# Stick-breaking attention with queries on the partitions, and its running sums by a VectorE scan

## The diff under test

Queries lie on the partitions now, and a head's keys along the columns: 144 keys (16 meta and 128) for the first 128 queries, and 272 for the others, 416 columns for a head. The running sums become one `tensor_tensor_scan` of VectorE over the reversed columns of both heads, where a table of ones and zeros (`going`) keeps the sum at zero up to the mask's edge. VectorE subtracts the sums from z, and ScalarE takes the exponential. TensorE turns the resulting weights back to keys on partitions (`sb_turned`, one step later); VectorE copies the masked diagonal blocks out and ScalarE the others. The products with the triangular and ones matrices and the meta bank are gone.

```diff
 CA = dict(ident=(0, P), ones=(128, P), before=(256, P), headmean=(384, P), iota=(512, E), iota4p8=(544, EG),
           iota4=(548, EG), steps7=(552, 7), rope_cos=(568, 64), rope_sin=(632, 64), fold=(696, EG + E))
 CA_N = 696 + EG + E
-CC = dict(cos=(0, LK), sin=(LK, LK), negtri=(544, P), negones=(672, P), valid=(800, P), invalid=(928, DIAG),
-          decay=(1312, RH * DIAG), decay_meta=(1312 + RH * DIAG, RH * TOK), negtri_meta=(1312 + RH * DIAG + RH * TOK, P))
-CC_N = 1312 + RH * DIAG + RH * TOK + P
+SEG = META + P
+ZW = SEG + LK
+CC = dict(cos=(0, LK), sin=(LK, LK), valid=(544, P), going=(672, 2 * ZW), decay=(672 + 2 * ZW, RH * DIAG),
+          decay_meta=(672 + 2 * ZW + RH * DIAG, RH * TOK))
+CC_N = 672 + 2 * ZW + RH * DIAG + RH * TOK
 
 
...
         gn_tmp = flat(hnrow)[:, 0:TT * RDV]
         sT = tail.take(RH, DIAG)
         sTm = tail.take(RH, TOK)
-        EL = shaped(shared[:, 0:6 * DIAG], 6, DIAG)
+        Lq = shaped(shared[:, 0:4 * ZW], 2, 2, ZW)
+        after = flat(sTm)[:, 0:2 * ZW]
         aT = shaped(shared[:, 6 * DIAG:12 * DIAG], 6, DIAG)
         hnT = shaped(mem[:, at_h2:at_h2 + KD * LK], KD, LK)
         rest = Region(at_h2 + KD * LK, at_rows - at_h2 - KD * LK)
-        Lm, aTm = rest.take(TOK), rest.take(2, TOK)
+        aTm = rest.take(2, TOK)
         late = Region(at_rows, 3 * D + KD * TOK)
...
             return buf[:, 2 * (s % 3):2 * (s % 3) + 2, :]
 
         def z_banks(s):
-            return PS[:, 2 * (s % 2):2 * (s % 2) + 2, 0:DIAG]
+            return PS[:, 2 * (s % 2):2 * (s % 2) + 2, 0:ZW]
+
+        def diag_bank(s):
+            return PS[:, 2 * (s % 2), :]
+
+        def rest_bank(s):
+            return PS[:, 2 * (s % 2) + 1, :]
 
...
 
             for u in range(8):
                 unit_out(u)
+            def turned_rest(s):
+
+                G, lo = s // 2, 64 * (s % 2)
+                a.wait_ge(S["aT_psum"], s + 1)
+                if s >= 3:
+                    a.wait_ge(S["vals_psum"], (s - 3) // 2 + 1)
+                a.activation(pairs_of(aT, s)[:, :, P:TOK], shaped(rest_bank(s)[:, 0:TOK], 2, P), ACT.Copy)
+                a.activation(aTm[lo:lo + 64, G % 2, :], rest_bank(s)[lo:lo + 64, TOK:2 * TOK], ACT.Copy).then_inc(S["aT_rest"], 1)
+
             for s in range(N_STEPS):
                 G, first = s // 2, FIRST_STEP + 3 * s
-                if s % 2 == 0:
-                    a.wait_ge(S["mz_psum"], G + 1)
-                    if G:
-                        a.wait_ge(S["m_psum"], G)
-                    softplus_tail(Lm, PS[:, 4, 0:TOK]).then_inc(S["splm_done"], 1)
                 a.wait_ge(S["z_psum"], s + 1)
-                if s >= 3:
-                    a.wait_ge(S["cum_psum"], s - 2)
-                    a.wait_ge(S["m_psum"], (s - 3) // 2 + 1)
-                softplus_tail(pairs_of(EL, s), z_banks(s)).then_inc(S["spl_done"], 1)
-                for u in (first, first + 1):
-                    if u < FIRST_STEP + 8:
-                        unit_out(u)
+                if s >= 2:
+                    a.wait_ge(S["aT_psum"], s - 1)
+                softplus_tail(Lq[:, s % 2], z_banks(s)).then_inc(S["spl_done"], 1)
+                if first < FIRST_STEP + 8:
+                    unit_out(first)
+                if s:
+                    turned_rest(s - 1)
+                if first + 1 < FIRST_STEP + 8:
+                    unit_out(first + 1)
                 if s == 7:
                     gate_copy(g_v7, "v7", "m7", 1)
                 a.wait_ge(S["arg_done"], s + 1)
-                a.activation(pairs_of(aT, s), pairs_of(aT, s), ACT.Exp).then_inc(S["aT_ready"], 1)
-                if s % 2 == 1:
-                    a.wait_ge(S["argm_done"], G + 1)
-                    a.activation(aTm[:, G % 2, :], aTm[:, G % 2, :], ACT.Exp).then_inc(S["aTm_ready"], 1)
+                a.activation(Lq[:, s % 2], Lq[:, s % 2], ACT.Exp).then_inc(S["a_ready"], 1)
...
             v.wait_ge(S["ld_consts2"], 16)
             for u in range(8, FIRST_STEP):
                 unit_out(u)
+            def turned_diag(s):
+
+                v.wait_ge(S["aT_psum"], s + 1)
+                if s >= 3:
+                    v.wait_ge(S["vals_psum"], (s - 3) // 2 + 1)
+                own = pairs_of(aT, s).rearrange("p i (b n) -> p i b n", n=P)[:, :, 0:3:2]
+                v.tensor_tensor(own, shaped(diag_bank(s), 2, 2, P), K2["valid"].unsqueeze(1).unsqueeze(1).to_broadcast([P, 2, 2, P]), ALU.mult)\
+                    .then_inc(S["aT_diag"], 1)
+
             for s in range(N_STEPS):
                 G, first = s // 2, FIRST_STEP + 3 * s
-                if s % 2 == 0:
-                    v.wait_ge(S["splm_done"], G + 1)
-                    v.scalar_tensor_tensor(Lm, PS[:, 4, 0:TOK], 0.0, Lm, ALU.max, ALU.add).then_inc(S["Lm_ready"], 1)
+                L = Lq[:, s % 2]
                 v.wait_ge(S["spl_done"], s + 1)
-                L = pairs_of(EL, s)
                 v.scalar_tensor_tensor(L, z_banks(s), 0.0, L, ALU.max, ALU.add)
-                v.drain()
-                for o in (0, TOK):
-                    last = v.tensor_tensor(L[:, :, o:o + P], L[:, :, o:o + P], K2["valid"].unsqueeze(1).to_broadcast([P, 2, P]),
-                                           ALU.mult)
-                last.then_inc(S["L_ready"], 1)
                 if s == 3:
                     weight_diff("g", 0, g_diff)
                 if s == 4:
@@ -1506,16 +1520,12 @@
                 for u in (first, first + 1):
                     if FIRST_STEP + 8 <= u < FIRST_GATE:
                         unit_out(u)
-                v.wait_ge(S["cum_psum"], s + 1)
-                if s >= 3:
-                    v.wait_ge(S["vals_psum"], (s - 3) // 2 + 1)
-                v.scalar_tensor_tensor(pairs_of(aT, s), z_banks(s), 0.0, K2["invalid"].unsqueeze(1).to_broadcast([P, 2, DIAG]),
-                                       ALU.min, ALU.add).then_inc(S["arg_done"], 1)
-                if s % 2 == 1:
-                    v.wait_ge(S["m_psum"], G + 1)
-                    if G >= 2:
-                        v.wait_ge(S["vals_psum"], G - 1)
-                    v.tensor_scalar(aTm[:, G % 2, :], PS[:, 4, 0:TOK], 0.0, None, ALU.min).then_inc(S["argm_done"], 1)
+                v.drain()
+                v.tensor_tensor_scan(after, K2["going"], flat(L)[:, ::-1], 0.0, ALU.mult, ALU.add)
+                v.drain()
+                v.tensor_tensor(L, z_banks(s), shaped(after, 2, ZW)[:, ::-1, ::-1], ALU.subtract).then_inc(S["arg_done"], 1)
+                if s:
+                    turned_diag(s - 1)
                 if FIRST_STEP + 8 <= first + 2 < FIRST_GATE:
...
                 if s == 7:
                     v.wait_ge(S["prod_copied"], gate_act["u2", 1])
                     gate_added(gate_part(0, 1, 1), g_u2, "m4", 1)
+            turned_diag(N_STEPS - 1)
 
             for n in range(2 * RH):
...
             def sb_z(s):
 
                 if s >= 2:
-                    pe.wait_ge(S["arg_done"], s - 1)
-                for part, keys, q0 in ((slice(0, TOK), META, 0), (slice(TOK, DIAG), META + P, P)):
+                    pe.wait_ge(S["aT_diag"], s - 1)
+                    pe.wait_ge(S["aT_rest"], s - 1)
+                for t in range(TT):
                     for i in range(2):
                         r = 64 * i
-                        last = mm(PS[:, 2 * (s % 2) + i, part], kR[r:r + 64, s, keys:keys + P], qR[r:r + 64, s, q0:TOK],
-                                  start=q0 == 0, stop=False, skip_group_check=True)
+                        last = mm(PS[:, 2 * (s % 2) + i, SEG * t:SEG * t + SEG + P * t], qR[r:r + 64, s, P * t:P * t + P],
+                                  kR[r:r + 64, s, 0:SEG + P * t], start=t == 0, stop=True, skip_group_check=True)
                 last.then_inc(S["z_psum"], 1)
 
-            def sb_meta_z(G):
-
-                if G:
-                    pe.wait_ge(S["argm_done"], G)
-                for gg in range(4):
-                    h = 4 * G + gg
-                    r, m = 64 * (h % 2), h // 2
-                    last = mm(PS[32 * gg:32 * gg + 32, 4, 0:TOK], kR[r:r + 64, m, 0:32], qR[r:r + 64, m, :],
-                              start=True, stop=False, skip_group_check=True)
-                last.then_inc(S["mz_psum"], 1)
-
-            def sb_cum(s):
-
-                pe.wait_ge(S["L_ready"], s + 1)
-                for i in range(2):
-                    b, L = 2 * (s % 2) + i, EL[:, 2 * (s % 3) + i, :]
-                    mm(PS[:, b, 0:DIAG], K2["negtri"], L, start=False, stop=False, skip_group_check=True)
-                    last = mm(PS[:, b, P:TOK], K2["negones"], L[:, TOK:DIAG], start=False, stop=True, skip_group_check=True)
-                last.then_inc(S["cum_psum"], 1)
-
-            def sb_meta_cum(G):
-
-                pe.wait_ge(S["L_ready"], 2 * G + 2)
-                pe.wait_ge(S["Lm_ready"], G + 1)
-                for q0, part in ((0, slice(0, TOK)), (P, slice(TOK, DIAG))):
-                    for gg in range(4):
```

(57 more changed lines are left out.)

## The program it belongs to

```python
def stick_breaking(q, k, v):
    Lp, d = q.shape[2], q.shape[3]
    scale = d ** -0.5
    outs = []
    for i in range(Lp // CHUNK):
        lk = (i + 1) * CHUNK
        q_blk = q[:, :, i * CHUNK:lk]
        k_pre, v_pre = k[:, :, :lk], v[:, :, :lk]
        z = jnp.einsum('bhtd,bhsd->bhts', q_blk, k_pre) * scale
        t_pos = i * CHUNK + jnp.arange(CHUNK)
        s_pos = jnp.arange(lk)
        valid = (s_pos[None, :] < t_pos[:, None]) & (s_pos[None, :] >= PAD)
        log_not = jnp.where(valid, jax.nn.log_sigmoid(-z), 0.0)
        after = lax.cumsum(log_not, axis=3, reverse=True) - log_not
        a = jnp.where(valid, jnp.exp(jax.nn.log_sigmoid(z) + after), 0.0)
        outs.append(jnp.einsum('bhts,bhse->bhte', a, v_pre))
    return jnp.concatenate(outs, axis=2)
```

## The kernel as it stood

| what | before |
|---|---|
| median of 3 runs | 1563.19 us (1560.93 to 1566.29) |
| the profiled execution | span 1559.2 us; no other time is recorded for it |
| TensorE matmul, busy in the span | 1292.0 us (83%) |
| VectorE, busy in the span | 531.0 us (34%) |
| ScalarE, busy in the span | 195.2 us (13%) |
| one VectorE pass over a step's z (L1486), 128x768 | 958 ns |
| one ScalarE pass over a step's z (L837), 128x768 | 843 ns |

### Its profile

How to read it: one execution, slowest core, us unless ns; L and a number is a source line. 1 busy time by engine, 2 the same in 40 slices (tenths; PEclk the granted TensorE clock), 3 DMA queues, 4 the chain that set the end, 5 groups by cost and what they waited for, 6 DMA issues and landing times.

```text
span 1559.2 us, 25180 instructions
## 1 busy us (share of the span) xinstructions
PE 1292.0 (83%) x11036; PEld 834.0 (53%) x11036; DVE 531.0 (34%) x985; ACT 195.2 (13%) x401; POOL 41.4 (3%) x84
## 2 busy tenths in 40 slices
PE   5999977666676666666666899999999999999998
PEld 4685554333343343333443766458544477688843
DVE  1655521111111111111111312433446463466653
ACT  4214100000000000000000222310011210111100
POOL 1201000000000000000000100000000000000000
PEclk9999999788888888878887999999999999999999
DMA  9979799999999999999999532333244345445541
GB/s 349 354 285 340 327 404 430 431 430 431 431 430 431 432 429 431 431 431 431 431 431 414 218 130 95 127 136 128 104 158 150 108 154 171 134 146 175 176 179 54
DMA packets 85853, 447.37 MB, mean 287 GB/s; under 512 B 3948, under 2 KB 27664, under 8 KB 72096
## 3 DMA queue, kind: packets, MB, share of 16 engines
q1 hardware_dynamic: 83520, 441.20, 70.9%
q10 hardware_dynamic: 1008, 3.74, 0.6%
q0 software_dynamic: 1264, 1.55, 0.4%
HBM read 445.41 MB, written 1.06 MB: 286 GB/s over the span
## 4 chain that ended last, share of the span: by engine, by line
issue 90%; PE 5%; DVE 2%; POOL 1%; POOLq 1%; DVEq 1%; ACT 0%
PE PS L2014 2%; PE PS L1942 2%; POOL mem L589 0%; PE PS L1855 0%; PE PS L2127 0%; DVE mem L1137 0%; DVEq L1128 0%; PE PS L1847 0%; POOL mem L581 0%; DVE mem L1168 0%; POOL mem L642 0%; POOLq L588 0%; DVE mem L1127 0%; PE PS L2003 0%; PE PS L1982 0%
## 5 line engine op out<-in xcount | busy, mean ns | idle before, releaser
L2127 PE MATMUL PS<-mem 128*32 128x192 f32 x4096 | 210.1, 366 | 105.1 <-DMA mem<-in_w_up 73.2
L2127 PEld LDWEIGHTS PS<-mem 128*32 128x32 f32 x4096 | 150.4, 123 | 158.1 <-DMA mem<-in_w_up 83.4
L2140 PE MATMUL PS<-mem 128*32 128x256 f32 x1536 | 139.8, 537 | 97.4 <-DMA mem<-in_w_down 91.1
L2140 PEld LDWEIGHTS PS<-mem 128*32 128x32 f32 x1536 | 63.2, 150 | 167.0 <-DMA mem<-in_w_down 98.5
L2200 PE MATMUL PS<-mem 128*128 128x256 f32 (+1 forms) x392 | 124.1, 472 | 1.4 <-issue 1.4
L2566 PE MATMUL PS<-mem 128*128 128x256 f32 x560 | 122.6, 379 | 0.0
L2182 PE MATMUL PS<-mem 128*128 128x256 f32 (+1 forms) x512 | 115.6, 387 | 0.3 <-DVE mem L1385 0.3
L1311 DVE TENSOR_TENSOR mem<-mem,PS 128x192 f32<-128x192 f32 x32 | 11.3, 354 | 300.5 <-ACT mem L791 300.5
L2566 PEld LDWEIGHTS PS<-mem 128*128 128x128 f32 x560 | 105.6, 190 | 14.2 <-ACT mem L986 0.3
L2182 PEld LDWEIGHTS PS<-mem 128*128 128x128 f32 x512 | 96.8, 190 | 17.5 <-DVE mem L1385 0.6
L2409 PE MATMUL PS<-mem 128*128 128x512 f32 x224 | 98.4, 594 | 0.7 <-ACT mem L907 0.7
(11 more groups left out here) (351 smaller groups left out, 1349.8 us busy)
## 6 DMA issues: line engine op xcount, KB each, us to landing
mem<-in_w_gate SPq DMA_DIRECT2D x32, 3072.0 KB, 38.7
mem<-in_w_up SPq DMA_DIRECT2D x31, 3072.0 KB, 39.3
mem<-in_w_down SPq DMA_DIRECT2D x31, 3072.0 KB, 38.7
mem<-in_w_in SPq DMA_DIRECT2D x26, 2048.0 KB, 7.8
mem<-in_w_mod SPq DMA_DIRECT2D x12, 2048.0 KB, 16.7
mem<-in_w_ffn_in SPq DMA_DIRECT2D x22, 1024.0 KB, 7.1
mem<-in_w_ffn_out SPq DMA_DIRECT2D x5, 2048.0 KB, 7.9
mem<-in_w_ret_out SPq DMA_DIRECT2D x4, 2048.0 KB, 7.9
```

The lines of the kernel that those rows point to most:

```text
L2127: last = mm(PS[32 * gg:32 * gg + 32, 2 * h + 1, 192 * j:192 * j + 192], xTe[:, h, c, :], w[:, o:o + 192], start=c == 0 and j == 0, stop=c ...
L2140: last = mm(PS[32 * gg:32 * gg + 32, 2 * h, 0:256], hTe[:, h, j, :], slots[:, 3 * h + 2, o:o + 256], start=j == 0, stop=j == JE - 1, skip_ ...
```

## On the chip

The kernel now needs 0.59% less time.

The changed kernel takes 1554.02 us (median of 4 runs, 1551.41 to 1557.95), beside 1564.54 us for the kernel before (4 runs, 1560.93 to 1566.29). The ratio is 0.9941 with a 95% interval of 0.9926 to 0.9955: 9.2 us less, between 7.0 and 11.6 us. The profiled execution took 1552.4 us, with a span of 1550.6 us.

What follows compares the result with a forecast made beforehand. TensorE, busy all the time in the 144 us of the eight steps, was taken as the bound. Its 28.7 us removed less 1, 6.6 and 6.4 us added made nearly 15 us less: 1548.5 us, range 1542 to 1557 us.

Steps and rivals of the forecast that it cites:

- TensorE sets the pace, and what leaves it leaves the end: In the 144 us holding the eight steps TensorE is always busy, so time removed there should come off the whole launch.
- The removed products, put at 28.7 us: TensorE's triangular and ones products, 13.1 and 6.1 us, and meta keys' sums and scores, 2.8 + 2.6 + 2.5 + 1.6 us.
- The added work, put at 14.0 us: New TensorE work: 1 us for wider z products, 6.6 us for 48 transposes, 6.4 us for products with 32-column weights.
- the wider scores: The products z on TensorE, 416 columns in place of 384 for a head, were put at 1 us more.
- the turning of the weights: Added on TensorE: 48 transposes at 6.6 us and 32 products with 32-column weights at 6.4 us.
- Nearly no new wait, perhaps 1 us: TensorE would hardly wait anew in the eight steps, perhaps 1 us where VectorE's weight sums stand ahead of a scan.
- The scan as the danger: If VectorE's scan took several plain passes, TensorE would wait 2 to 3 us in each step: about 1570 us.
- A step's chain from scores to exponential: Eight passes of about 0.9 us, some 9 us with hand-overs; weights wanted only after 18 us or so.

## Review

### Why the prediction was right in direction, and its saving too large by more than half

The kernel became faster because TensorE has less to do in a stage that TensorE fills from end to end: its busy time fell by 11.2 us. The stage of the eight steps shrank from 188.9 to 180.1 us, and the launch by 9.2 us (7.0 to 11.6); the forecast was 1548.5 us, nearly 15 us less, with the measured 1554.0 us inside its range of 1542 to 1557 us.

**TensorE sets the pace, and what leaves it leaves the end: right.** What follows the stage lasted 456.9 us before and 456.7 us after. With the products of the running sums left out of the old kernel, 19.7 us of TensorE from start to next start, the launch became 18.4 us shorter.

**The removed products, put at 28.7 us: the term that was mis-sized, and the main cause of the gap.** The prediction added up busy times of groups. A matmul's record runs on for a while after the next one has started, and where small groups of different shape take turns, busy time counts these stretches twice: the groups of the stage before add up to 203.4 us in 188.6 us. From start to next start the removed blocks take 21.9 us (14.4 for the heads' sums, 5.3 for the meta keys' sums, 2.3 for their scores, each rounded), 6.8 us less than the price. The kernel before without the heads' and meta keys' sums settles it: they were 26.2 us by busy times and 19.7 us by starts, and without them the stage became 18.4 us shorter with 0.9 us of new waiting, so that they were worth 19.3 us.

The Trainium skill says in "Perfetto Trace Analysis", section "Tensor Engine Instruction (MATMUL, LD_WEIGHTS)", that the profiler computes a matmul's end by a model and does not observe it; no run here can show that. It says in "TensorE: Matmul & The Clock Gate", section "Step-by-step: what each phase is for", that the drain of one matmul overlaps the fill of the next. The trace agrees that successive matmuls overlap: a pair of records with a length of 0.38 us is followed by the next product 0.22 us after its start.

**The added work, put at 14.0 us (1 + 6.6 + 6.4 us): over-priced too, by 3.1 us.** By starts the wider scores cost 0.4 us in place of 1, and the turning of the weights 10.5 us in place of 13.0. Of the 2.5 us in the turning, 1.4 us comes from the products with 32-column weights: the prediction doubled the price of the rows it had, since two strips of columns are used at a time in place of four, to 6.4 us, and they were busy for 5.0 us. The rest is overlap again. With the turning done twice the stage grew by only 8.7 us. The removed work was over-priced by 24% and the added by 22%, but the removed was twice as much, so the errors did not cancel: 14.7 us became 11.1 us.

**Nearly no new wait, perhaps 1 us: about right in size, and wrong in what waits for what.** TensorE waits once, for 1.6 us, at the scores of the fifth step. The prediction looked at when the weights are wanted, and put the danger where VectorE's weight sums stand ahead of a scan. But TensorE does not wait for the weights; it waits for the PSUM banks of the scores two steps back, which VectorE's masked copy hands back. In program order that copy stood behind the copies of the values and the scan, and VectorE idled 2.3 us ahead of the last of these copies, for TensorE's own products. The weight work of that step had ended 4 us before that copy began and cost nothing. With the masked copy moved ahead of the copies of the values and the scan, the wait was gone and the stage 1.6 us shorter.

**The scan as the danger: dear, but hidden.** It takes 1.89 us for 832 columns, 1.85 times a plain pass of 1.02 us. That roughly agrees with the Trainium skill, "DVE: opcode table, instruction layouts, handler registers and perf-mode slots", section "6. Datapath and trigger behaviour", by which the scan runs at half throughput. A step's chain from scores to exponential took 10.9 us where the prediction said some 9, and its weights were wanted after 18.0 us, as predicted, so the scan had room. With the scan done twice, 15.1 us more of VectorE, the stage grew by 6.1 us, and half of that was lost behind a wait that had grown to 3.5 us, at a granted clock of 0.50 and then 0.60 on average.

In sum 21.9 us left TensorE and 10.9 us came, read from start to next start, and one wait took 1.6 us: 9.5 us less, where the stage shrank by 8.8 us. About the other 0.7 us stands behind the added blocks, where the second record of a unit starts 0.10 us later than elsewhere. The forecast's range held because it was wide, not because its sum was right. No run settles how much the single wait weighs in the launch, since 1.6 us is less than the launch varies.

### What to carry to other kernels

Price a block of matmuls by the time from its first start to the start of what follows it, read from the timeline; busy times of short groups that take turns add up to more than the time they fill, here 28.7 us for 21.9. A simple test is whether the groups' busy times add up to the stretch they stand in. Where work moves from the engine that is full to one that is half idle, look not only for who wants its result, but also for who wants its buffer back: an instruction that frees a bank is best put ahead of long ones, and of ones that wait for TensorE themselves. Here that was worth 1.6 us of the stage.

### What the runs showed that was not expected

A wait can cost twice. With the scan done twice over, and one wait of TensorE thereby grown from 1.57 to 3.54 us, the products after it ran at a granted clock of 0.50, the level of 1.2 GHz, and then 0.60 on average for 5.9 us, and lost 3.1 us more than the wait; behind the wait of 1.57 us in the changed kernel the scores took 0.97 us, as ever, at a granted clock of 1.00.

A change of shape has a price of its own: a block of six transposes and four products with 32-column weights took 1.31 us, and twice as much of both in one block 2.40 us, so that 0.22 us of each block goes to its edges, and the unit behind it loses another 0.10 us.
